# Dense queries and first expert products as three rounded products, from weights split during the prompt attention

## The chip, the cores and the metric

The kernel runs on one core of one Trainium2 chip. The metric is the device time of one execution in microseconds. TensorE (PE), VectorE (DVE), ScalarE (ACT), GpSimd (POOL) and SyncE (SP) run programs of their own and meet through semaphores; SP issues most DMAs.

## The reference

One step of a one-layer streaming encoder in float32, on 512 prompt rows and 8 x 16 sample rows, with 1024 features:

```python
h = rmsnorm(x);  z = h @ w_in
# eight softmax heads with a forget bias and eight latent heads; causal, chunk causal; samples also over a cache
x = x + concat(attention outputs) @ w_o
h2 = rmsnorm(x)
q = rmsnorm_per_head(h2 @ w_pq)                 # 8 heads x 256
s1, s2 = q[:, :128] . sub_keys[0], q[:, 128:] . sub_keys[1]      # 128 keys each
e, g = indices and softmax of the 16 best of the pairs of the 16 best of s1 and of s2
a = peer_u[e] . h2                              # 128 of 16384 experts per row
x = x + sum(gelu(a) * g * peer_v[e])
y = rmsnorm_final(x)
```

It returns y for all rows and the new keys, values, forget logits and latents.

## The kernel before

The 640 rows are five tiles of 128. Tiles 0 to 2 (384 rows, "dense", group 0, X in tile names) are multiplied with all 16384 experts; tiles 3 and 4 (group 1, Y) gather only the rows of their chosen experts. The stages, in order of time:

- *Projections*, to about 168 us.
- *Prompt attention*: 32 entries of `PLAN`, each for a pair of heads and a query tile (n = 0 to 31, four query tiles per pair, of 4, 1, 3 and 2 key tiles). TensorE makes scores, VectorE their maximum, ScalarE the exponentials (L879 to 889), VectorE scales them (`normalise`, L1589), TensorE turns them, ScalarE copies them (`copy_transposed`, L891) and TensorE multiplies with the values. ScalarE's order is the loop at L961: exponentials of n, then the copy of n - 2. The last copy of outputs is VectorE's `copy_out` (L1598). GpSimd has no work here.
- *Output products and norms* of the three dense tiles (L1244 to 1279, `norm` L1616). TensorE turns the normed rows h2 into PSUM; ScalarE copies them to `h2T` (`copy_turned`, L916).
- *Dense query heads*, eight of them (L1359), each with one sample's attention. `queries` (L1281) makes two chunks of eight f32 products of 384 columns; then key scores on TensorE, and on VectorE the best 16 of each (`half_choices`) and, every second head, the pairs (`pair_choices`). The weights come per head (1 MB, `load_query_weights`, L484) into two buffers.
- *Gates*, an order written by hand in `later()` (L388), which all engines walk: 48 turns that build the dense gates and write them to DRAM, with the queries of the sample tiles and, between them, twelve of sixteen "products ahead" (`multiply_ahead`, L1394: eight f32 products of 384 columns of a key block with h2; the block is loaded at L573, the result goes by `aout` to DRAM). The other four follow after `fold_rows` (L1386), which puts x into six PSUM banks. SP issues `first_loads` (L564), what the main loop starts with, during the last ones.
- *Main loop* over 128 expert blocks, from about 784 us. A key block is rounded by ScalarE to `float32r` (`uh`), VectorE subtracts that from the block (`ul`), and three passes uh x hh, uh x hl, ul x hh (L1446 to 1450) take the place of one f32 product. hh is ScalarE's rounding of h2T (L983), hl the rest (L1836), made by VectorE just before the loop.

SP's program around the change: after the forget logits' loads (about 138 us) it waits for the first scores (L513), then loads the output weights (four blocks of 1 MB), the x rows and gffn; it waits for all attention outputs (L519) and loads keys and query weights; then per head, behind `pq_done`, the next query weights and sample keys and values.

```python
for n_ in range(FIRST + 2):                    # ScalarE, L961
    if n_ < FIRST:
        exponentials(n_)
    if n_ >= 2:
        copy_transposed(n_ - 2)
for k in range(KD):                            # TensorE, L1294 (L1398 alike)
    last = mm(out[:, c], x.wpq[h % 2][:, k, c * P:(c + 1) * P], x.h2T[:, k, :], start=(k == 0), stop=(k == KD - 1))
```

Of the kernel before, what the change touches and what calls it, by code (L numbers as in the profile page):

```python
# [2 lines left out]

# [4 lines left out]
F32 = mybir.dt.float32  # L8
# [43 lines left out]
TURNS = NTD // PART  # L52
LAST_ORDER = [*range(TD, T), *range(TD)]
AHEAD = TG * GI
BEHIND = 4
IN_LOOP = STEPS - 1

# [44 lines left out]
def peer_step_kernel(nc, t_in, t_out):  # L102
# [4 lines left out]
    with ExitStack() as ctx:  # L107
# [89 lines left out]
        def group(g):  # L197
# [3 lines left out]
            def run(block, skip=0):  # L201
# [13 lines left out]
                tile("x2" + tag, [P, n, D]), tile("h2T" + tag, [P, KD, n * P], at="h2TY" if g else "hl"),  # L215
                [tile(f"wpq{tag}{k}", [P, KD, 2 * P]) for k in range(2)],
# [19 lines left out]
        eidx = tile("eidx", [P, TG * SEL], U32)  # L236

# [21 lines left out]
        ua = [tile(f"ua{k}", [P, KD, P], at=("ub0", "uh0")[k]) for k in range(2)]  # L259
# [5 lines left out]
        ahead = nc.dram_tensor("first_products", [AHEAD, P, NTD], F32, kind="Internal").ap()  # L265
        ps = ctx.enter_context(nc.psum_tensor("ps", [P, 8, 512], F32))
# [36 lines left out]
        hh_ready, hl_ready = sem("hh_ready"), sem("hl_ready")  # L303
# [21 lines left out]
        ss3_ready, rt4_ready, y_ready, y_stored = (  # L325
            sem(n) for n in ("ss3_ready", "rt4_ready", "y_ready", "y_stored"))
# [23 lines left out]
        def probabilities(n, x):  # L350
            return prob[:, (2 * n + x) % 6] if n < FIRST else probS[:, x]

# [87 lines left out]
        def _(sp):  # L440
# [45 lines left out]


# [34 lines left out]
            for h in range(2):  # L522
                load_query_weights(0, h)
# [5 lines left out]
            load_out_weights(1, range(2))  # L529
            for h in range(2, PH):  # L530
                sp.wait_ge(pq_done, h - 1)
                load_query_weights(0, h)
                load_keys(h)
                if h > 2:
                    load_values(h - 1)
            sp.wait_ge(pq_done, PH)
# [35 lines left out]
            def load_ahead(a):  # L572
                ld(ua[a % 2][:].rearrange("p k e -> p (k e)"), t_in["peer_uT"][STEPS * a]).then_inc(ua_loaded[a % 2], 16)  # L573

            load_ahead(0)
            for stage_, x in later():
                if stage_ == "scores" and x + 2 < PH:
                    sp.wait_ge(pq_done, PH + x + 1)
                    load_query_weights(1, x + 2)
                elif stage_ == "ahead":  # L580
                    if x + 1 < AHEAD:
                        if x >= 1:
                            sp.wait_ge(ahead_done, x)
                        load_ahead(x + 1)
                    sp.wait_ge(ahead_copied, x + 1)
                    ld(ahead[x], aout[:]).then_inc(ahead_stored, 16)
                    if x == AHEAD - BEHIND + 1:
# [38 lines left out]
        def _(pool):  # L626
# [163 lines left out]
        def _(act):  # L790
# [125 lines left out]
            def copy_turned(t):  # L916
                g, at = (0, t) if t < TD else (1, t - TD)
                for q in range(2):
                    act.wait_ge(h2t_done, 2 * t + q + 1)
                    A(GR[g].h2T[:, 4 * q:4 * q + 4, at * P:(at + 1) * P],  # L920
                      ps[:, 4 + q].rearrange("p (c k) -> p c k", c=4), ACT.Copy).then_inc(h2t_copied, 1)
# [61 lines left out]
            for t in range(TD):  # L983
                cols = slice(t * P, (t + 1) * P)
                A(hh[:, :, cols], GR[0].h2T[:, :, cols], ACT.Copy).then_inc(hh_ready, 1)
# [60 lines left out]
            for u, t in enumerate(LAST_ORDER[:TG]):  # L1046
                act.wait_ge(ss3_ready, u + 1)
                A(small[:, 45 + t:46 + t], small[:, 40 + t:41 + t], ACT.Sqrt, scale=1.0 / D,
                  bias=eps_col[:, 0:1]).then_inc(rt4_ready, 1)
            for t in range(TD):  # L1050
                if t < TD - 1:
                    act.wait_ge(dense_done, (TD - 1) * (TG * GI - 1) + t + 1)
                else:
# [4 lines left out]
                  bias=eps_col[:, 0:1]).then_inc(rt4_ready, 1)  # L1058

        @block.tensor  # L1060
        def _(pe):
# [208 lines left out]
            def transpose_h2(t):  # L1270
                pe.wait_ge(h2_ready, t + 1)
                src = h2X[:, t % 2] if t < TD else h2Y[:, t - TD]
                for q in range(2):
                    if t >= 1:
# [720 lines left out]
```

## Time and profile before

| | us |
|---|---|
| three runs | 1813.36, 1816.78, 1815.34 (median 1815.34) |
| profiled execution | 1816.99 |
| its span, first to last instruction | 1815.0 |
| TensorE, VectorE, GpSimd, ScalarE busy | 1719.6, 1550.9, 1073.6, 733.9 |

All times of the trace are of the profiled execution, in microseconds from the span's start. Busy times of TensorE overlap from one product to the next, so the rate of products is read from their starts. "Idle before, <-X" says how long an engine stood before an instruction and what ended it.

### The profile page before, as it was taken

What the parts mean: (1) busy time and instruction counts of PE and PEld (TensorE: products, weight loads), DVE (VectorE), ACT (ScalarE), POOL (GpSimd) and SP (SyncE); (2) the same over time, 40 slices, a digit from 0 to 9 for tenths busy, and PEclk for the clock granted to TensorE, in tenths of its full rate; (3) what the DMA queues carried; (4) which work ended last, traced back from release to release, by engine and by line L of the source; (5) the groups of instructions that cost most, each with busy time, mean ns of one, the idle gap of its engine ahead of it and who ended that gap; (6) DMA issues with size and microseconds to landing.
All of it is one profiled execution on the core that took longest, in us unless ns stands there. A gap on an engine that the chain in (4) does not pass through costs nothing.

```text
span 1815.0 us, 27614 instructions
## 1 busy us (share of the span) xinstructions
PE 1719.6 (95%) x8865; PEld 1417.0 (78%) x8865; DVE 1550.9 (85%) x3258; ACT 733.9 (40%) x1199; POOL 1073.6 (59%) x776
## 2 busy tenths in 40 slices
PE   6998999999889989979999999999999999999997
PEld 5884654666478777768888898898889889888986
DVE  3328642488997988979999999999999999999999
ACT  5315640433244434434344434434443443444443
POOL 0013000033564755558888788888888888888883
PEclk9999999999899999989999999999999999999999
DMA  8122022432234646499999999999999999999997
GB/s 329 42 69 113 28 94 86 131 123 78 86 136 154 215 157 210 136 383 395 417 417 417 410 414 418 417 417 418 417 418 416 419 416 417 418 417 418 416 419 300
DMA packets 174412, 526.45 MB, mean 290 GB/s; under 512 B 18672, under 2 KB 56624, under 8 KB 170384
## 3 DMA queue, kind: packets, MB, share of 16 engines
q0 software_dynamic: 73728, 268.47, 36.6%
q1 hardware_dynamic: 75856, 232.05, 33.1%
q10 hardware_dynamic: 24768, 25.17, 4.0%
q8 instruction: 33, 0.54, 0.1%
q14 instruction: 27, 0.22, 0.0%
HBM read 491.63 MB, written 33.98 MB: 290 GB/s over the span
## 4 chain that ended last, share of the span: by engine, by line
PE 36%; DVE 25%; issue 13%; POOL 11%; DMA 7%; ACT 6%; POOLq 0%; DVEq 0%; ACTq 0%; SPq 0%
DVE ubuf L1857 7%; DMA ubuf<-in_peer_u,ix 6%; PE ps L1295 6%; POOL ubuf L706 5%; POOL vbuf L706 5%; PE ps L1399 4%; PE ps L1342 4%; DVE x2Y L1878 3%; PE ps L1428 3%; DVE ul L1472 3%; PE ps L1264 2%; DVE x2Y L1882 2%; PE ps L1095 2%; PE ps L1096 2%; PE ps L1097 2%
## 5 line engine op out<-in xcount | busy, mean ns | idle before, releaser
L706 POOL DMA_INDIRECT ubuf<-in_peer_u,ix x256 | 432.6, 1690 | 115.4 <-issue 100.4
L706 POOL DMA_INDIRECT vbuf<-in_peer_v,ix x256 | 362.9, 1418 | 77.9 <-issue 77.6
L1446 PE MATMUL ps<-hh,uh 128*128 128x384 f32 x896 | 301.5, 336 | 5.7 <-ACT uh L1028 5.7
L1857 DVE SCALAR_TENSOR_TENSOR ubuf<-ubuf,h2Y 128x1024 f32<-128x1024 f32 x256 | 302.9, 1219 | 4.3 <-DMA ubuf<-in_peer_u,ix 4.2
L1447 PE MATMUL ps<-hl,uh 128*128 128x384 f32 x896 | 301.7, 337 | 0.0
L1428 PE MATMUL ps<-vh,acth 128*128 128x512 f32 x768 | 243.4, 398 | 9.4 <-DVE actl L1472 9.3
L1428 PE MATMUL ps<-vl,acth 128*128 128x512 f32 x768 | 241.6, 395 | 0.0
L1428 PE MATMUL ps<-vh,actl 128*128 128x512 f32 x768 | 241.3, 395 | 0.0
L1446 PEld LDWEIGHTS ps<-hh,uh 128*128 128x128 f32 x896 | 168.9, 188 | 11.2 <-issue 6.3
L1450 PE MATMUL ps<-hh,ul 128*128 128x384 f32 x896 | 175.2, 337 | 0.0
L1447 PEld LDWEIGHTS ps<-hl,uh 128*128 128x128 f32 x896 | 169.0, 189 | 4.8
L1428 PEld LDWEIGHTS ps<-vh,acth 128*128 128x128 f32 x768 | 142.4, 189 | 38.0 <-DVE actl L1472 14.8
L1428 PEld LDWEIGHTS ps<-vl,acth 128*128 128x128 f32 x768 | 145.0, 189 | 34.4
L1428 PEld LDWEIGHTS ps<-vh,actl 128*128 128x128 f32 x768 | 145.0, 189 | 34.2
L1044 ACT ACTIVATE acth<-actv 128x384 fp32r<-128x384 f32 x128 | 67.4, 526 | 249.7 <-DVE actv L1871 249.7
L1882 DVE SCALAR_TENSOR_TENSOR x2Y<-vbuf,wts,x2Y 128x1024 f32 x128 | 163.3, 1276 | 0.0
L1878 DVE SCALAR_TENSOR_TENSOR x2Y<-vbuf,wts,x2Y 128x1024 f32 x128 | 163.3, 1276 | 0.0
L1036 ACT ACTIVATE gelu<-dots 128x2 f32<-128x2 f32 x128 | 26.1, 204 | 335.3 <-DVE ubuf L1857 335.3
L1450 PEld LDWEIGHTS ps<-hh,ul 128*128 128x128 f32 x896 | 158.3, 188 | 0.0
L1472 DVE TENSOR_TENSOR vl<-vb,vh 128x1024 fp32r<-128x1024 f32 x128 | 157.0, 1226 | 0.0
L737 POOL TENSOR_SCALAR asel<-iota,i1T,gT 128x128 f32<-128x128 f32 x96 | 113.2, 1188 | 69.2 <-PE ps L1342 60.9
L1472 DVE TENSOR_TENSOR ul<-ub,uh 128x1024 fp32r<-128x1024 f32 x112 | 136.5, 1219 | 4.4 <-ACT uh L1028 2.8
(362 smaller groups left out, 3022.7 us busy)
## 6 DMA issues: line engine op xcount, KB each, us to landing
vb<-in_peer_v SPq DMA_DIRECT2D x129, 512.0 KB, 6.6
ub<-in_peer_uT SPq DMA_DIRECT2D x113, 512.0 KB, 7.0
gbuf<-gate_matrix SPq DMA_DIRECT2D x68, 384.0 KB
gate_matrix<-stage ACTq DMA_DIRECT2D x12, 2048.0 KB, 8.2
wpqX<-in_wpq SPq DMA_DIRECT2D x8, 1024.0 KB, 5.0
wpqY<-in_wpq SPq DMA_DIRECT2D x8, 1024.0 KB, 5.6
ua<-in_peer_uT SPq DMA_DIRECT2D x16, 512.0 KB, 4.6
w_oX<-in_w_o SPq DMA_DIRECT2D x4, 1024.0 KB, 7.9
```

The lines of the kernel that those rows point to most:

```text
L706: nc.gpsimd.indirect_dma_start(out=dst[slot][:, e, :], out_offset=None, in_=t_in[table], in_offset=bass.IndirectOffsetOnAxis(ix[:, group, ...
L737: ins = nc.gpsimd.tensor_scalar(asel[:, k % RING, j], iota[:], i1T[:, tok:tok + 1], gT[:, tok:tok + 1], ALU.is_equal, ALU.mult)
L1295: last = mm(out[:, c], x.wpq[h % 2][:, k, c * P:(c + 1) * P], x.h2T[:, k, :], start=(k == 0), stop=(k == KD - 1))
L1342: last = mm(ps[:, 6 + half, j * P:(j + 1) * P], bsel[:, k % RING, tok], asel[:, k % RING, tok], start=True, stop=True)
L1428: ins = mm(ps[:, 2 * d + half], a[:, d * P:(d + 1) * P], v[:, half * 512:(half + 1) * 512], start=False, stop=ends_turn and n == 2, skip_g ...
L1446: mm(ps[:, 6 + slot, 0:NTD], uh[slot][:, k], hh[:, k], start=(k == 0), stop=False)
L1447: mm(ps[:, 6 + slot, 0:NTD], uh[slot][:, k], hl[:, k], start=False, stop=False)
L1450: last = mm(ps[:, 6 + slot, 0:NTD], ul[s][:, k], hh[:, k], start=False, stop=(k == KD - 1))
L1472: V.tensor_tensor(low, full, high.bitcast(F32), ALU.subtract).then_inc(done, 1)
L1857: ins = V.scalar_tensor_tensor(out=ubuf[s][:, e], in0=ubuf[s][:, e], scalar=1.0, in1=row(h2Y), op0=ALU.mult, op1=ALU.mult, accum_out=dots[ ...
L1878: V.scalar_tensor_tensor(out=row(x2s), in0=vbuf[s][:, 0], scalar=wts[:, s, 0:1], in1=row(x2s), op0=ALU.mult, op1=ALU.add).then_inc(half_do ...
L1882: V.scalar_tensor_tensor(out=row(x2s), in0=vbuf[s][:, 1], scalar=wts[:, s, 1:2], in1=row(x2s), op0=ALU.mult, op1=ALU.add).then_inc(acc_don ...
```

## The change

ScalarE and GpSimd split 32 pieces of 128 x 1024 numbers during the prompt attention: 16 of the query weights (two per head) and the sixteen first key blocks. SP loads a piece into one of three slots, ScalarE rounds it, GpSimd subtracts (in place), and SP stores both parts to DRAM tensors. The slots lie where x's dense rows and the first block of output weights come later, so those two loads wait for all stores. The dense h2T is copied from PSUM as rounded numbers straight to hh; VectorE subtracts hh from PSUM for hl after each norm. Dense queries and products ahead become three passes of eight products each, with the rests loaded apart (queries: one buffer; products ahead: one buffer for the first twelve, two for the last four). The third dense tile of x goes to DRAM and comes back before the fold, as its place takes key rests. The old hh copies and hl subtractions go, with TensorE's wait for them ahead of the loop.

```diff
+PIECE = 1024
+QUERY_PIECES = PH * KD * 2 * P // PIECE
+PIECES = QUERY_PIECES + AHEAD
+SPLIT_SLOTS = 3
...
+            def load_rounded_weights(h):
+                ld(GR[0].wpq[h % 2][:].bitcast(F32).rearrange("p k c -> p (k c)"), query_parts[0][h]).then_inc(wpq_loaded[h % 2], 16)
+            def load_weight_rests(h):
+                ld(wpql[:].bitcast(F32).rearrange("p k c -> p (k c)"), query_parts[1][h]).then_inc(rests_loaded, 16)
...
-            sp.wait_ge(s_done, 1)
-            sp.wait_ge(qs_ready, 3)
-            sp.wait_ge(ncs_ready, 1)
-            load_out_weights(0, range(4))
+            flat_queries = t_in["wpq"].rearrange("h p k c -> h p (k c)")
+            first_keys = [t_in["peer_uT"][STEPS * a] for a in range(AHEAD)]
+            for p in range(PIECES + 2):
+                if p >= 2:
+                    sp.wait_ge(piece_rest, p - 1)
+                    sp.wait_ge(piece_stored, 32 * (p - 2))
+                    for half, to in zip((piece_hi, piece_lo), piece_of(list(zip(query_parts, key_parts)), p - 2)):
+                        ld(to, half[(p - 2) % SPLIT_SLOTS][:].bitcast(F32)).then_inc(piece_stored, 16)
+                if p < PIECES:
+                    ld(piece[p % SPLIT_SLOTS][:], piece_of([(flat_queries, first_keys)], p)[0]).then_inc(piece_loaded[p % 2], 16)
+                if p == 5:
+                    sp.wait_ge(s_done, 1)
+                    sp.wait_ge(qs_ready, 3)
+                    sp.wait_ge(ncs_ready, 1)
+                    load_out_weights(0, range(1, 4))
+                    ld(gffn[:], t_in["gffn"]).then_inc(gffn_loaded, 16)
+            sp.wait_ge(piece_stored, 32 * PIECES)
+            load_out_weights(0, range(1))
             load_rows(0)
-            ld(gffn[:], t_in["gffn"]).then_inc(gffn_loaded, 16)
             sp.wait_ge(o_copied, PAIRS)
...
+            ld(third_rows, GR[0].x2[:, 2]).then_inc(third_moved, 16)
             for h in range(2, PH):
                 sp.wait_ge(pq_done, h - 1)
-                load_query_weights(0, h)
+                load_weight_rests(h - 1)
+                load_rounded_weights(h)
...
+            for p in range(PIECES):
+                s = p % SPLIT_SLOTS
+                pool.wait_ge(piece_rounded, p + 1)
+                nc.gpsimd.tensor_tensor(piece_lo[s][:], piece[s][:], piece_hi[s][:].bitcast(F32), ALU.subtract).then_inc(piece_rest, 1)
...
+            def round_piece(p):
+                s = p % SPLIT_SLOTS
+                act.wait_ge(piece_loaded[p % 2], 16 * (p // 2 + 1))
+                A(piece_hi[s][:], piece[s][:], ACT.Copy).then_inc(piece_rounded, 1)
+            pieces = iter(range(PIECES))
             for n_ in range(FIRST + 2):
                 if n_ < FIRST:
                     exponentials(n_)
                 if n_ >= 2:
                     copy_transposed(n_ - 2)
+                for p in itertools.islice(pieces, 2 if n_ % 4 == 0 else 1):
+                    round_piece(p)
...
+            def rounded_queries(h, c, out):
+                cols = slice(c * P, (c + 1) * P)
+                w_hi, w_lo = GR[0].wpq[h % 2], wpql
+                for k in range(KD):
+                    mm(out, w_hi[:, k, cols], hh[:, k], start=(k == 0), stop=False)
+                if h > 0:
+                    for k in range(KD):
+                        mm(out, w_hi[:, k, cols], hl[:, k], start=False, stop=False)
+                if c == 0:
+                    pe.wait_ge(rests_loaded, 16 * (h + 1))
+                for k in range(KD):
+                    last = mm(out, w_lo[:, k, cols], hh[:, k], start=False, stop=(h > 0 and k == KD - 1))
+                if h == 0:
+                    if c == 0:
+                        pe.wait_ge(h2_split, 2 * TD)
+                    for k in range(KD):
+                        last = mm(out, w_hi[:, k, cols], hl[:, k], start=False, stop=(k == KD - 1))
+                return last
...
                 for k in range(KD):
-                    last = mm(ahead_bank(a), ua[a % 2][:, k], GR[0].h2T[:, k], start=(k == 0), stop=(k == KD - 1))
+                    mm(ahead_bank(a), ua[a % 2][:, k], hh[:, k], start=(k == 0), stop=False)
+                    mm(ahead_bank(a), ua[a % 2][:, k], hl[:, k], start=False, stop=False)
+                pe.wait_ge(ual_loaded[rest_slot(a)], 16 * rest_count(a))
+                for k in range(KD):
+                    last = mm(ahead_bank(a), ual[rest_slot(a)][:, k], hh[:, k], start=False, stop=(k == KD - 1))
...
+            def split_normed(t):
+                for q in range(2):
+                    part = (slice(None), slice(4 * q, 4 * q + 4), slice(t * P, (t + 1) * P))
+                    dve.wait_ge(h2t_copied, 2 * t + q + 1)
+                    V.tensor_tensor(hl[part], normed_bank(t, q).rearrange("p (c k) -> p c k", c=4), hh[part].bitcast(F32),
+                                    ALU.subtract).then_inc(h2_split, 1)
             norm(0)
             norm(1)
+            split_normed(0)
             norm(2)
+            split_normed(1)
+            split_normed(2)
```

## Rows read from the trace of the kernel before

**Rows 1.** The page, part 2: busy share of the DMA engines in 40 slices

```profile
DMA  8122022432234646499999999999999999999997
```

**Rows 2.** Windows: stretch and its length, then busy time (count) by engine, granted clock, DMA

```profile
168.90:259.90 91.00, 80.25 (x666) 52.35 (x664) 57.94 (x175) 56.80 (x162) 0.00 (x0) 1.00 0.17 70
...
380.50:419.00 38.50, 36.35 (x217) 23.79 (x217) 35.09 (x177) 15.02 (x29) 17.05 (x19) 0.94 0.39 127
602.00:664.00 62.00, 60.36 (x353) 49.64 (x352) 56.89 (x181) 29.29 (x37) 41.47 (x37) 1.00 0.53 183
...
172.00:176.00 4.00, 3.38 (x31) 2.62 (x30) 2.79 (x9) 3.38 (x10) 0.00 (x0) 1.00 1.01 426
...
104.00:105.00 1.00, 1.00 (x9) 1.00 (x8) 0.00 (x0) 0.00 (x0) 0.00 (x0) 1.00 1.03 387
...
302.00:309.50 7.50, 3.21 (x18) 2.40 (x16) 3.90 (x5) 2.57 (x5) 0.31 (x1) 0.78 0.00 0
```

**Rows 3.** DMA issues: transfer, queue, count, size of one, us to landing

```profile
out_y<-yout SPq DMA_DIRECT2D x5, 512.0 KB, 2.7
```

**Rows 4.** Groups by line and shape: count, busy us, mean ns, idle before

```profile
L985 ACT ACTIVATE hh<-h2TX 128x1024 fp32r<-128x1024 f32 x3 | 2.9, 1042 | 0.0
...
L678 POOL TENSOR_TENSOR onehot2X<-onehot2X 128x768 f32<-128x768 f32 x4 | 8.6, 2142 | 0.3
...
L678 POOL TENSOR_TENSOR onehotX<-onehotX 128x768 f32<-128x768 f32 x3 | 5.4, 1796 | 0.2
...
L675 POOL TENSOR_TENSOR onehot2Y<-onehot2Y,i16fY 128x1024 f32<-128x1024 f32 x4 | 13.1, 3273 | 34.8 <-DVE onehot2Y L1711 34.8
...
L1624 DVE TENSOR_TENSOR x2X<-x2X,ps 128x1024 f32<-128x1024 f32 x3 | 3.7, 1222 | 33.8 <-PE ps L1264 33.8
```

**Rows 5.** Timelines of ScalarE and VectorE: start, duration, what, idle before

```profile
170.17 0.20 ACT L888 ACTIVATION_READ_ACCUMULATOR prob<-ps,stat 128x1 f32 x1
...
235.56 0.81 ACT L903 ACTIVATE probT<-ps 128x768 f32<-128x768 f32 x1
...
259.62 0.28 DVE L1605 COPY oTY<-ps 128x128 f32<-128x128 f32 x1
...
502.30 0.29 ACT L913 ACTIVATE small<-small,eps_col 128x1 f32<-128x1 f32 x1 [9.92 <-DVE small L1629]
```

**Rows 6.** The chain of waits: f32 chunks (x16 for 8 products), a rounded block

```profile
342.20 5.16 PE ps L1295 x16
...
548.26 5.16 PE ps L1399 x16
...
811.16 0.17 PE ps L1446
...
813.96 1.40 PE ps L1450 x8
```

**Rows 7.** VectorE's waits, 308 to 510 and 508 to 775 us; its timeline

```profile
DVE stat L1592 <- ACT probS L888: 13.2, 5, 3.7
...
DVE bsel L1743 <- PE ps L1342: 24.5, 8, 5.1
...
402.89 0.17 DVE L1592 RECIPROCAL stat<-stat 128x2 f32<-128x2 f32 x1 [2.40 <-ACT probS L888]
```

**Rows 8.** The way into the main loop: chain, and VectorE's timeline

```profile
776.95 16.49 DMA gbuf<-gate_matrix
...
778.93 3.50 DVE L1472 TENSOR_TENSOR hl<-h2TX,hh 128x1024 fp32r<-128x1024 f32 x3 [6.37 <-PE ps L1399]
784.44 1.23 DVE L1472 TENSOR_TENSOR ul<-ub,uh 128x1024 fp32r<-128x1024 f32 x1 [2.02 <-ACT uh L1028]
```

**Rows 9.** Timelines of VectorE and GpSimd: the same two scalings, alone and beside GpSimd

```profile
330.10 0.63 DVE L1595 TENSOR_SCALAR probS<-probS,stat 128x272 f32<-128x272 f32 x2
...
386.84 2.60 DVE L1595 TENSOR_SCALAR probS<-probS,stat 128x272 f32<-128x272 f32 x2
...
383.95 3.45 POOL L675 TENSOR_TENSOR onehotX<-onehotX,i16fX 128x1536 f32<-128x1536 f32 x1
```

More of the change, by code:

```diff
@@ L214, in group @@
                 [tile(f"w_o{tag}{k}", [P, 2, D]) for k in range(4)],
-                tile("x2" + tag, [P, n, D]), tile("h2T" + tag, [P, KD, n * P], at="h2TY" if g else "hl"),
-                [tile(f"wpq{tag}{k}", [P, KD, 2 * P]) for k in range(2)],
+                tile("x2" + tag, [P, n, D]), tile("h2TY", [P, KD, n * P]) if g else None,
+                [tile(f"wpq{tag}{k}", [P, KD, 2 * P], F32 if g else F32R) for k in range(2)],
                 tile("pq" + tag, [P, 2, n * P]), tile("pq2" + tag, [P, 2, n * P]),
@@ L236, in peer_step_kernel @@
         eidx = tile("eidx", [P, TG * SEL], U32)
+        wpql = tile("wpqh", [P, KD, 2 * P], F32R)
+        piece = [tile(f"piece{k}", [P, PIECE], at="x2X", skip=8 * PIECE * k) for k in range(SPLIT_SLOTS)]
+        piece_lo = [tile(f"piece_lo{k}", [P, PIECE], F32R, at="x2X", skip=8 * PIECE * k) for k in range(SPLIT_SLOTS)]
+        piece_hi = [tile(f"piece_hi{k}", [P, PIECE], F32R, at="x2X", skip=8 * PIECE * k + 4 * PIECE) for k in range(SPLIT_SLOTS)]
         gT, i1T, i2T = (tile(n, [P, NTD], at="selT", skip=4 * NTD * k) for k, n in enumerate(("gT", "i1T", "i2T")))
@@ L258, in peer_step_kernel @@
         dots, gelu, wts = (tile(n, [P, PER, GROUP], at="dgw", skip=32 * (k + 1)) for k, n in enumerate(("dots", "gelu", "wts")))
-        ua = [tile(f"ua{k}", [P, KD, P], at=("ub0", "uh0")[k]) for k in range(2)]
+        ua = [tile(f"ua{k}", [P, KD, P], F32R, at=("ub0", "uh0")[k]) for k in range(2)]
+        ual = [tile("ual0", [P, KD, P], F32R, at="x2X", skip=8 * D), tile("ual1", [P, KD, P], F32R, at="wpqY1", skip=4 * D)]
+        x2_third = tile("x2_third", [P, D], at="wpqY1")
         aout, gah = tile("aout", [P, NTD]), tile("gah", [P, 2, NTD])
@@ L351, in probabilities, with piece_of, rest_slot, rest_count @@
             return prob[:, (2 * n + x) % 6] if n < FIRST else probS[:, x]
+        def piece_of(parts, p):
+            h, half = divmod(p, 2)
+            cols = slice(half * PIECE, (half + 1) * PIECE)
+            return [a[h][:, cols] if p < QUERY_PIECES else b[p - QUERY_PIECES] for a, b in parts]
+        def rest_slot(a):
+            return 0 if a < AHEAD - BEHIND else (a - AHEAD + BEHIND) % 2
+        def rest_count(a):
+            return sum(rest_slot(e) == rest_slot(a) for e in range(a + 1))
+        def normed_bank(t, q):
+            return ps[:, (4, 6, 4, 4, 4)[t] + q]
         def late_query_cols(h):
@@ L521, in _ @@
             ld(keysT[:], t_in["keysT"]).then_inc(keys_loaded, 16)
-            for h in range(2):
-                load_query_weights(0, h)
+            load_rounded_weights(0)
+            load_weight_rests(0)
+            load_rounded_weights(1)
             for b in range(2):
@@ L579, in _ @@
                     load_query_weights(1, x + 2)
+                elif stage_ == "scores" and x == PH - 1:
+                    sp.wait_ge(pq_done, 2 * PH)
+                    ld(x2_third[:], third_rows).then_inc(third_moved, 16)
                 elif stage_ == "ahead":
@@ L1277, in transpose_h2 @@
                         k = 4 * q + c
-                        last = tr(ps[:, 4 + q, c * P:(c + 1) * P], src[:, k * P:(k + 1) * P], ident[:])
+                        last = tr(normed_bank(t, q)[:, c * P:(c + 1) * P], src[:, k * P:(k + 1) * P], ident[:])
                     last.then_inc(h2t_done, 1)
@@ L1293, in queries @@
                         between()
+                    if g == 0:
+                        last = rounded_queries(h, c, out[:, c])
+                        continue
                     for k in range(KD):
@@ L1835, in _ @@
             dve.wait_ge(ahead_done, AHEAD)
-            for t in range(TD):
-                cols = slice(t * P, (t + 1) * P)
-                low_part(hl[:, :, cols], GR[0].h2T[:, :, cols], hh[:, :, cols], hh_ready, t + 1, hl_ready)
             for first, count in ((actl_ready, 1), (vl_ready, 1), (g_used, 2), (ga_ready, 2), (acc_done, PER)):
```

54 lines of the change are left out of this document (35 added, 19 removed).

## The prediction

> **What bounds the kernel now.** I read the page first, then the windows by stage, the chain of waits, and inside the stages the timelines. The page's slices [rows 1] show the kernel's two halves: the DMA engines are full from the 18th slice (771 us) on, where the main loop is made ready and runs, and have room before. The edits lie before it, so I take the loop as unchanged and ask only when it starts.
>
> Prompt attention runs from 168.9 to 259.9 us: TensorE is busy 80.25 of 91.00, ScalarE 56.80, VectorE 57.94, GpSimd 0 and DMA a mean 70 GB/s [rows 2]. So GpSimd and the DMA engines have room, ScalarE has 34 us. In the dense query heads TensorE is busy 36.35 of 38.50, among the gates 60.36 of 62.00, with VectorE at 35.09 and 56.89 [rows 2]: TensorE sets the pace there, VectorE is close behind.
>
> **The split in the attention.** There are 32 pieces (16 of query weights, 16 of keys), each 512 KB. A piece is loaded, rounded by ScalarE, subtracted by GpSimd, and both parts are stored: 0.524 MB in, 1.049 MB out, 1.573 MB in all on SP's one queue. 32 pieces are 50.3 MB. Loads reach 426 GB/s and stores 387 GB/s when the queue is full [rows 2]; 91 us at 426 hold 38.8 MB. The traffic doesn't fit under the attention as it stands, and this decides the forecast.
>
> It can't hide elsewhere, as ScalarE's order ties the attention to it. The rounding of a piece stands in ScalarE's program between two pairs' exponentials: two in every fourth iteration, one in the others, so pieces 0 and 1 follow n = 0 and pieces 30 and 31 follow n = 24. While ScalarE waits for a piece, the next exponentials, the copies of turned probabilities, and behind them VectorE's maxima and TensorE's scores stand still.
>
> *The loop of one piece.* SP loads piece p only after it has issued the stores of p-2; for that GpSimd must have subtracted p-2, and the stores of p-3 must have landed. A 512 KB store lands 2.7 us after its issue [rows 3]; at 387 GB/s 1.36 of it is data, 1.34 fixed. Two stores: 1.34 + 2.71 = 4.05 us. The load behind them: 4.05 + 1.23 = 5.3. Rounding costs 1.04 us (the like copy of 128x1024, [rows 4]). The subtraction has no row: two-operand additions of 768 columns on GpSimd took 2.14 and 1.80 us, so 1024 give 2.4 to 2.9; the multiplication of 1024 with a broadcast operand took 3.27 [rows 4]. I take 2.6, as the additions are nearest, and 3.3 as the upper end. With 0.2 for the handovers the round trip is 5.3 + 1.04 + 2.6 + 0.2 = 9.1 us. Two pieces share it (p waits for p-2), so 4.55 per piece by the trip, 4.05 by the stores; the DMA time alone is 3.94. I take **4.5 us per piece**.
>
> The Trainium skill (DMA: Bandwidth & Descriptors, Anatomy of one DMA) puts a DMA, measured there as issued by GpSimd, at about 2.0 us fixed plus bytes over 436 GB/s, the fixed part mostly the receipt of the write, heaviest with HBM as target. By it the two stores would be 4.4 us, the trip 9.5, and my sum 5 us higher; the store's row bears out a shorter fixed part.
>
> *The sum.* The first exponentials end at 170.4 [rows 5]; rounding and subtraction of piece 0 end at 174.0, when piece 2 is loaded. Pieces 3 to 31 follow: 29 x 4.5 = 130.5. At p = 5 SP also loads three blocks of output weights and gffn, 3.67 MB, in the same queue: 8.6 us at 426 GB/s, hidden today [rows 2]. So piece 31 is issued at 313.1, lands 5.3 later and is rounded by 319.5. Today that point of ScalarE's program (the copy behind n = 24's exponentials) ends at 236.4, and the last copy of attention ends at 259.9 [rows 5]: 23.5 us still to run. The attention ends at 343.0 in place of 259.9: **+83.1 us**. ScalarE's 32 x 1.04 = 33 us and GpSimd's 32 x 2.6 lie inside that wait.
>
> Behind the pieces SP waits for all stores, then loads w_o's first block and the x rows: about 322.1 + 4.05 + 3.8 + 3.7 = 333.7, before 343.0. The cover is the attention's tail of 23.5 us; were the pieces later in that tail, output products would wait for it.
>
> Bounds: nothing but data at 426 GB/s from 174.0 on gives 50.9 MB, 119.5 us, an end near 319.5, +60. With 3.3 for the subtraction and ScalarE a microsecond late at each piece the trip is 10.8, 5.4 per piece, +109. A stretched attention leaves TensorE busy under half the time; where it was busy 3.21 of 7.50 us its granted clock averaged 0.78, so part of that stretch ran at 1.2 GHz in place of 2.4 [rows 2]. I take 0, and up to +8 for the range.
>
> **Dense products.** Eight f32 products of 384 columns take 5.16 us, for queries and products ahead alike; the loop's 24 rounded ones take 4.20 (811.16 to 815.36) [rows 6]. So 0.96 us is saved per chunk, 16 chunks of each kind: 15.4 us each on TensorE, 31 at most.
>
> Queries: heads 0 and 1 are on the chain whole, of the later six every second one (the pair's choices on VectorE cover the other). VectorE waits 13.2 us for exponentials in this stage, 2.40 in a middle pair [rows 7], so 1.9 per head goes through. Five heads give 9.6; less about a microsecond for handovers: **-8.5**. Bounds 4 and 15.4.
>
> Products ahead: twelve stand among the gates. VectorE waits 24.5 us for TensorE there [rows 7], enough for 12 x 0.96 = 11.5; in the stretch where VectorE and GpSimd lead, one or two are lost: **-9**. The last four follow the fold back to back and now want 1 MB of keys each in 4.2 us. Three of them precede the gates' load, 2.9 us, but the DMA engines are full while that load runs for 16.49 us [rows 8]: **-2**. Bounds for all sixteen: 6 and 16.
>
> **Small parts.** The six subtractions that make hl out of PSUM cost 0.65 us each (half of a 1024-wide addition out of PSUM, 1.22 [rows 4]). VectorE makes them while it waits for output products and then for the first query, and TensorE does two of three passes first: 0, at most 1.3. The old ones, 3.50 us, ended at 782.4 and VectorE then waited 2.02 us for ScalarE [rows 8]: 0 for their removal. The rounding copies, 2.9 us [rows 4], stood before a wait of ScalarE of 9.92 [rows 5]: 0. The rests of the query weights (1 MB per head, loaded once the head before last is done) are wanted after 2.8 us of passes, with the head's scores and the sample's attention queued behind TensorE's wait; the gap is over 5 us: 0, up to 1 per head. The rests of the first twelve key blocks are loaded as soon as the block before is copied, with gates and a head between: 0. The third row tile's trip to DRAM is two 512 KB transfers far ahead of the fold: 0.
>
> **Sum:** 1816.99 + 83.1 - 8.5 - 9 - 2 = 1880.6 on the profiled execution (span 1815.0); the median of the runs shown is 1.65 lower: **1879 us**.
>
> **Rivals.** (1) *The queue paces.* If subtraction and handovers are shorter, the data alone set 4.0 us per piece: 14.5 us less, 1864. For it: the queue is 3.94 of my 4.5. Against: the trip has no slack to spare.
>
> (2) *A slower trip.* VectorE's two scalings took 0.63 us alone and 2.60 while GpSimd multiplied [rows 9]; the stretched attention puts each pair's scalings beside a subtraction. If that, or ScalarE's own work, holds the trip at 10.8, it is 5.4 per piece: 26 us more, 1905. Against: a pair's scalings have a whole iteration before ScalarE needs their result.
>
> The Trainium skill (SBUF — State Buffer, Who interferes with whom) says that GpSimd and a VectorE operation that takes both ports exclude each other for a whole instruction, the first to start winning. The 2.60 us agree; by that rule a subtraction could also be the one to wait, some 0.3 us for each scaling.
>
> (3) *The other side: faster.* The mechanism is stores and loads passing the DMA engines side by side, without sharing their time. Place: SP's queue between 174 and 260. Then ScalarE alone paces the attention: 56.80 / 8 + 5 x 1.04 = 12.3 us for four pairs that now take 11.4, +6 over 25 pairs, so 1815.3 + 6 - 19.5 = 1802. It decides from 2.3 us per piece down (174.0 + 8.6 + 6.4 + 23.5 + 29 x 2.3 = 279.2, where the products pay for the delay); that is 684 GB/s. Against it: no window of this trace exceeds 426.
>
> (4) *It doesn't do what it says:* the products stay off the path, because VectorE takes over at once. With gains of 6 in all: 1893. VectorE's 35.09 of 38.50 us [rows 2] speak for it, its waits [rows 7] against.
>
> **How the numbers follow.** Forecast 0.55 (1865 to 1893 by 4.2 to 4.8 us per piece, and the gains' bounds), rival (1) 0.14, (2) 0.17, (3) 0.04, (4) 0.10. The range 1846 to 1908 takes in (1), (2) and (4), and leaves out the extremes of both bounds together and (3). A measurement tells about 0.2% from no change, 3.6 us. Only (3) or both favourable bounds at once come near that: faster 0.05, same 0.01, slower 0.94.
>
> **What would show it.** In the changed profile: ScalarE idle before the rounding line, ended by the piece's load; piece loads 4.5 us apart; DMA near 350 GB/s from 174 to 320; attention ending near 343; eight-product chunks of 5.16 replaced by 24 products of 4.2; loop start 62 us later. Wrong if the loads come under 3 us apart, if ScalarE never waits for a piece, or if output products wait for the weights after the attention's end.

## The result and the profile after

| | before | after |
|---|---|---|
| median of four runs | 1816.06 (1813.36 to 1818.69) | 1897.47 (1896.38 to 1898.57) |
| span of the profiled execution | 1815.0 | 1896.5 |

The changed kernel is slower: ratio 1.0448, 95% interval 1.0435 to 1.0461, or 81.4 us. The prediction said 1879, range 1846 to 1908.

The starts of five instructions that both traces have show where the time went (TensorE's and VectorE's timelines, us):

| | before | after | later by | change in the stage ahead of it |
|---|---|---|---|---|
| first output product | 260.05 | 362.80 | 102.8 | attention +102.8 |
| first sample query | 519.74 | 616.13 | 96.4 | dense queries -6.4 |
| fold | 752.54 | 839.33 | 86.8 | gates and twelve products -9.6 |
| first accumulation of the main loop | 794.20 | 876.39 | 82.2 | last four products, start -4.6 |
| end | 1815.0 | 1896.5 | 81.5 | main loop -0.7 |

The page of the changed kernel, part 2, against [rows 1]: TensorE and the DMA engines in 40 slices.

```profile
PE   6996566899888999888999999999999999999998
...
DMA  8022989626422567569999999999999999999997
```

The DMA engines are now eight to nine tenths busy in slices five to seven as well (190 to 332 us), and TensorE falls to five and six tenths there. Windows of the changed kernel (columns as in [rows 2]): attention as far as all of it holds pieces, and 90 us from its middle.

```profile
168.90:340.00 171.10, 98.58 (x504) 59.25 (x503) 65.22 (x141) 75.40 (x162) 74.00 (x32) 0.67 0.87 304
```
```profile
215.00:305.00 90.00, 60.58 (x308) 36.76 (x308) 37.03 (x82) 42.30 (x91) 41.70 (x19) 0.67 0.90 314
```

No engine that computes is near full: TensorE is busy 98.58 of 171.1 us, VectorE 65.22, ScalarE 75.40, GpSimd 74.00. What does ScalarE wait for? Its groups and GpSimd's, 165 to 345 us:

```profile
L1037 ACT ACTIVATE piece_hi<-piece 128x1024 fp32r<-128x1024 f32 x32 | 33.7, 1056 | 94.6 <-DMA piece<-in_wpq 53.3 <-DMA piece<-in_peer_uT 41.4
```
```profile
L787 POOL TENSOR_TENSOR piece_lo<-piece,piece_hi 128x1024 fp32r<-128x1024 f32 x32 | 75.0, 2344 | 113.2 <-ACT piece_hi L1037 113.2
```

ScalarE stands 94.6 us ahead of roundings, every time for a piece's load, and 1.0 us for TensorE ahead of its copies of 128x1024, although the granted clock fell to 0.67. The rounding takes 1.056 us (predicted 1.04), the subtraction 2.344 (2.6). The chain of waits in the middle of the key pieces shows one trip:

```profile
278.64 5.51 DMA piece<-in_peer_uT
...
284.17 1.07 ACT piece_hi L1037
...
285.31 2.35 POOL piece_lo L787
...
287.68 0.32 SPq L558
...
288.51 5.10 DMA piece<-in_peer_uT
```

It repeats after 9.87 us here and 9.47 after that (the next load is issued at 297.98). But SP's queue also waits for something else (212 to 345 us):

```profile
SPq L556 <- DMA keys_rests<-piece_lo: 40.4, 15, 3.3
SPq L556 <- DMA query_rests<-piece_lo: 34.6, 11, 4.0
SPq L558 <- POOL piece_lo L787: 7.4, 17, 0.8
```

Before each of these 26 pairs of stores SP waits first for the stores of the piece before (L556), then, where GpSimd isn't done yet, for the subtraction (L558). The wait that ends last counts, and not the longer one: 17 times it was GpSimd's, by 0.4 us on average, nine times the stores'. So the trip leads, and the landing of the stores is close behind it. SP's timeline gives the pace: piece 7 and piece 31 are loaded at

```profile
212.37 0.79 SPq L560 DMA_DIRECT2D piece<-in_wpq  x1
...
332.22 0.79 SPq L560 DMA_DIRECT2D piece<-in_peer_uT  x1
```

119.85 us for 24 pieces, **4.99 us per piece**: 5.14 from piece 7 to the first key piece (258.63), 4.91 from there on. The DMA issues of the stage (median us to landing) say what a piece's transfers take. The second store is issued 0.36 us behind the first, so a pair of the keys lands 4.3 us after its first issue. A load is issued 0.84 behind, and lands 6.0 us after it for the keys, 6.8 for the queries:

```profile
query_rests<-piece_lo SPq DMA_DIRECT2D x16, 512.0 KB, 4.5
piece<-in_peer_uT SPq DMA_DIRECT2D x16, 512.0 KB, 5.2
keys_rounded<-piece_hi SPq DMA_DIRECT2D x16, 512.0 KB, 2.7
keys_rests<-piece_lo SPq DMA_DIRECT2D x16, 512.0 KB, 3.9
piece<-in_wpq SPq DMA_DIRECT2D x14, 512.0 KB, 6.0
```

The last pair of stores has no load ahead of it in the queue (piece 31's rounding began at 337.49, so its load had landed), and the next instruction waits for it:

```profile
341.00 0.32 SPq L558 DMA_DIRECT2D keys_rounded<-piece_hi  x1
341.36 0.43 SPq L558 DMA_DIRECT2D keys_rests<-piece_lo  x1
345.18 0.33 SPq L548 DMA_DIRECT2D w_oX<-in_w_o  x1
```

Alone, two stores take 4.2 us from the first issue.

### The profile page after: what moved, and what is told of

It reads as the page before. It is cut to its first block, busy times and chain, and to the rows that moved or that the text cites. A ratio compares the mean times of both kernels' runs of the same rounds, so it can differ in the third digit from the quotient of the medians.

```text
span 1896.5 us, 28341 instructions
## 1 busy us (share of the span) xinstructions
PE 1728.3 (91%) x9121; PEld 1476.8 (78%) x9121; DVE 1569.1 (83%) x3261; ACT 760.3 (40%) x1228; POOL 1144.1 (60%) x808
## 4 chain that ended last, share of the span: by engine, by line
DVE 23%; PE 23%; POOL 19%; issue 17%; DMA 12%; ACT 5%; SPq 1%; POOLq 1%; DVEq 0%; ACTq 0%
POOL ubuf L774 8%; POOL vbuf L774 7%; DVE ubuf L1971 6%; DMA ubuf<-in_peer_u,ix 5%; PE ps L1444 3%; DVE x2Y L1992 3%; PE ps L1378 3%; DVE ul L1579 2%; DMA query_rests<-piece_lo 2%; PE ps L1342 2%; DVE x2Y L1996 2%; DMA piece<-in_peer_uT 2%; PE ps L1173 2%; PE ps L1174 2%; PE ps L1175 2%
## 5 line engine op out<-in xcount | busy, mean ns | idle before, releaser
L774 POOL DMA_INDIRECT ubuf<-in_peer_u,ix x256 | 427.2, 1669 | 111.8 <-issue 101.1
L774 POOL DMA_INDIRECT vbuf<-in_peer_v,ix x256 | 378.6, 1479 | 78.0 <-issue 77.7
L1579 DVE TENSOR_TENSOR ul<-ub,uh 128x1024 fp32r<-128x1024 f32 x112 | 137.0, 1223 | 12.3 <-ACT uh L1106 10.8
```

What stands on the lines that cost most here:

```text
L774: nc.gpsimd.indirect_dma_start(out=dst[slot][:, e, :], out_offset=None, in_=t_in[table], in_offset=bass.IndirectOffsetOnAxis(ix[:, group, ...
L1579: V.tensor_tensor(low, full, high.bitcast(F32), ALU.subtract).then_inc(done, 1)
```

## The experiments

My theory after the result: **two clocks**. A load waits, through ScalarE, GpSimd and SP's order, for the subtraction of the piece two before (a trip of about 9.4 us, two pieces on the way, 4.7 each), and a piece's stores wait until those of the piece before have landed (I took 4.7 from the first issue; the rows above give 4.3 for the keys and more behind the slower loads of the queries). Either alone holds a piece well above 4. Its rivals: the trip alone, the landing alone, the bytes (the DMA engines 0.9 busy), or ScalarE's and VectorE's own extra work.

**Gain alone (e1).** One piece is rounded and stored; everything that the three passes read comes from it.

```diff
-            for p in range(PIECES + 2):
...
+            ld(piece[0][:], t_in["peer_uT"][0]).then_inc(piece_loaded[0], 16)
+            sp.wait_ge(piece_rounded, 1)
+            for half in range(2):
+                ld(block_q[:, half * PIECE:(half + 1) * PIECE], piece_hi[0][:].bitcast(F32)).then_inc(piece_stored, 16)
```

> The changed kernel without the split: one block is loaded, rounded and stored, and all query weights, key blocks and their rests that the three passes of the products take are read from that one block (so the products come out as others than the reference's); the transfers are as many and as large as in the changed kernel. My theory (the products gain what the changed trace shows between its milestones: queries 6.4, products among the gates 9.6, the last four 1.5, the start of the main loop 3.8 us): attention ends within 2 us of the kernel before (260), time 1793 to 1800, ratio about 0.988 to before. Rival (4) of the prediction, the products stay off the path: 1808 to 1816. If part of the gain between the milestones in the changed kernel only came from a later start (work that lay ready): 1800 to 1808.

1795.3 us, ratio 0.9882 (0.9866 to 0.9898); output products begin at 260.26. The first sample query starts at 512.6, the fold at 735.4, the first accumulation at 771.2: gains of 7.3, 10.0 and 5.9 us. My theory; the products are on the path, so rival (4) falls.

**Loss alone (e2).** The kernel before with the pieces in SP's, ScalarE's and GpSimd's programs and the two loads deferred, and nothing that uses the parts.

```diff
+                for p in itertools.islice(pieces, 2 if n_ % 4 == 0 else 1):
+                    round_piece(p)
```

> The kernel before with the split of 32 pieces added and nothing that uses its parts. My theory (the loss is the split alone, and gains and loss add up): attention ends at 361 to 365, time 1916 to 1921, ratio about 1.057 to before. If the later stages of the changed kernel were slowed by the split too, or the late loads of output weights and rows cost more than they show, it is over 1925; if the loss shrinks later, as work that waits behind the attention runs beside it, it is 1895 to 1910.

1918.17 us, ratio 1.0565 (1.0546 to 1.0584). +5.65% and, from e1, -1.18% make +4.47%; the change measured +4.48%. Loss and gain add up, and all of the loss is the split with its two late loads.

**Both clocks off (e3).** A fourth slot; the load goes ahead of the stores, and stores wait only for those of the piece two before.

```diff
-                    sp.wait_ge(piece_rest, p - 1)
-                    sp.wait_ge(piece_stored, 32 * (p - 2))
-                    ...
-                if p < PIECES:
-                    ld(piece[p % SPLIT_SLOTS][:], ...)
+                if p < PIECES:
+                    if p >= 4:
+                        sp.wait_ge(piece_stored[p % 2], 32 * ((p - 4) // 2 + 1))
+                    ld(piece[p % SPLIT_SLOTS][:], ...)
+                if p >= 2:
+                    sp.wait_ge(piece_rest, p - 1)
+                    ...
```

> The changed kernel with a fourth slot (in the place of the second block of output weights, which is loaded behind the pieces like the first). A piece is loaded ahead of the stores of the piece two before, so three pieces share a trip, and the stores no longer wait until the stores of the piece just before have landed. Theory of the two clocks (the trip of two pieces, 9.4 us, and the landing of two stores, 4.7 us, each alone hold a piece at 4.7; the queue has room): 4.0 to 4.2 us per piece, attention ends at 336 to 342, time 1870 to 1877. Theory of the full DMA engines (busy 0.87 of the stage at 304 GB/s, so full at 350 GB/s, 4.5 us per piece): attention ends at 347 to 352, time 1881 to 1887. If ScalarE's and SP's own delays hold a piece at 4.9: no change, 1895 to 1900.

1870.97 us, ratio 1.0294 (1.0276 to 1.0312); attention ends at 335.8; pieces 8 to 31 come 4.33 us apart, a little over my 4.0 to 4.2. Of the 27 us by which attention ends sooner than in the changed kernel, 15.4 come between pieces 8 and 31; 11.1 lie ahead of piece 8 (loaded at 206.22 in place of 217.31), where one block of output weights less stands in the queue too. The same 90 us as above:

```profile
215.00:305.00 90.00, 62.53 (x356) 38.67 (x354) 41.65 (x94) 48.76 (x104) 48.22 (x22) 0.72 0.98 368
```

Here the queue itself is the bound: the engines are 0.98 busy and move 368 GB/s, and 1.573 MB at 368 take 4.27 us. In the changed kernel 0.90 busy went with 314: a share of 0.9 was no full queue. The Trainium skill (DMA: Bandwidth & Descriptors, Where 436 GB/s comes from) says that DRAM binds transfers between it and SBUF at about 358 GB/s per core. The 368 of loads and stores together are near that; loads alone at 426 [rows 2] are not, so the measurement decides.

**One clock off at a time (e5, e6).** In e5 GpSimd only passes the signal on; in e6 the stores no longer wait for the landing.

```diff
-                nc.gpsimd.tensor_tensor(piece_lo[s][:], piece[s][:], piece_hi[s][:].bitcast(F32), ALU.subtract).then_inc(piece_rest, 1)
+                pool.sem_inc(piece_rest, 1)
```
```diff
-                    sp.wait_ge(piece_stored, 32 * (p - 2))
                     for half, to in ...
+                if p >= 3:
+                    sp.wait_ge(piece_stored[(p - 3) % 2], 32 * ((p - 3) // 2 + 1))
```

> The changed kernel without GpSimd's subtractions: it only passes the signal on, and the rounded part is stored in both places (so rests are the rounded parts again, and the products come out doubled). The trip of a piece loses 2.35 of 9.4 us, the stores stay. Theory of the two clocks: the stores of a piece, waited for by the next ones, still land 4.7 us after the first issue, so 4.7 to 4.8 us per piece in place of 4.95; attention ends at 354 to 360, not at 362.8. If the trip alone sets the pace (rival 2 of the prediction: subtraction and its contention with VectorE are the price): 3.6 to 4.1 per piece, attention ends at 330 to 340.

> The changed kernel with three slots as it is, but SP issues the stores of a piece without waiting until those of the piece before have landed; only the next load still waits for that. Theory of the two clocks: the trip of two pieces, 9.4 us, still gives 4.7 to 4.8 per piece, attention ends at 355 to 361. If the landing of the stores is the price: 4.0 to 4.3 per piece, attention ends at 334 to 343.

Attention ends at 353.6 and at 358.6 (output copies done; 362.7 in the changed kernel), in single runs of 1890.0 and 1893.7 us: 4.85 and 4.96 us per piece from 7 to 31. The chains of waits show which clock was left: first e5 (290 to 303 us), then e6 (290 to 310):

```profile
by line: DMA keys_rests<-piece_hi 130.4%; SPq L558 7.4%; issue 2.0%; SPq L556 0.4%
...
293.29 0.32 SPq L558
...
293.65 4.35 DMA keys_rests<-piece_hi
...
298.06 0.32 SPq L558
```
```profile
by line: DMA piece<-in_peer_uT 75.5%; POOL piece_lo L788 23.6%; SPq L557 14.1%; ACT piece_hi L1038 10.6%; issue 2.2%
```

In e5 nothing but one pair of stores after the other; in e6 no store at all, only the trip. Either clock alone, freed, gives 4 to 9 us; both together 27. The pace itself hardly moves: 0.14 us per piece in e5, 0.04 in e6. Of e5's 9 us, 4.6 come ahead of the pace, as piece 2 is loaded at 171.90 in place of 176.53. A pair of stores takes 4.7 us in e5 (293.29 to 297.99) because it isn't alone: the load issued before it is still under way (its rounding begins at 294.61). e5's last pair, with no load ahead, takes 4.0 (331.21 to 335.21).

**The order turned (e7).** With three slots, the load ahead of the stores.

```diff
                 if p >= 2:
+                    sp.wait_ge(piece_stored, 32 * (p - 2))
+                if p < PIECES:
+                    ld(piece[p % SPLIT_SLOTS][:], ...)
+                if p >= 2:
                     sp.wait_ge(piece_rest, p - 1)
-                    sp.wait_ge(piece_stored, 32 * (p - 2))
                     for half, to in ...
-                if p < PIECES:
-                    ld(piece[p % SPLIT_SLOTS][:], ...)
```

> The changed kernel with the load of a piece ahead of the stores of the piece two before, instead of behind them: with three slots the load waits for the stores just issued, and the next stores queue behind the load. Theory of the two clocks: the chain is now load and two stores in one queue, waited for as a whole, 1.34 fixed and 3.94 data by the rows before the change, 5.3 to 5.9 us per piece: slower, attention ends at 372 to 392, time 1907 to 1927. If the trip sets the pace, three pieces share it: 4.0 to 4.3 per piece, attention ends at 334 to 343.

One run, 1947.1 us; attention ends at 411.9. Slower, as the two clocks say and the trip does not, but by more than I gave it. The chain (300 to 322 us) and ScalarE's timeline hold the reason:

```profile
307.31 0.33 SPq L557
...
308.17 5.95 DMA keys_rests<-piece_lo
```
```profile
311.64 1.06 ACT L1038 ACTIVATE piece_hi<-piece 128x1024 fp32r<-128x1024 f32 x1 [3.71 <-DMA piece<-in_peer_uT]
```

Three transfers that are issued together and waited for as a whole take 6.8 us from the first issue (307.31 to 314.11), not 5.3 to 5.9. The load, ahead in an empty queue, has landed after 4.3 us (the rounding waits for it until 311.64); the stores, issued 0.38 and 0.86 behind it and landing 5.2 and 5.95 after that, come at 5.6 and 6.8. So each store behind the load costs 1.2 to 1.3 us, near the full queue's rate, and it is the load that was too cheap in my sum: 1.34 + 1.23 = 2.6.

**Almost no stores (e8).** Loads, roundings and subtractions of 32 pieces; only piece 0 is stored.

> The changed kernel with loads, roundings and subtractions of all 32 pieces, but only one piece stored; all weights, keys and rests of the three passes are read from that one (so the products come out as others). A third of the bytes is left, and the trip loses the wait in the queue behind two stores. Theory of the two clocks: the trip is load 2.7, rounding 1.06, subtraction 2.35 and about 0.8 of handovers, 6.9 us for two pieces, 3.3 to 3.5 per piece: attention ends at 305 to 315. What rival (3) of the prediction said of free transfers, ScalarE alone sets the pace: 266 to 270. By what sixteen pieces cost without a wait for any (11.6 us with the key blocks alone): 283 to 290.

```diff
-                    sp.wait_ge(piece_stored, 32 * (p - 2))
-                    for half, to in zip((piece_hi, piece_lo), piece_of(list(zip(query_parts, key_parts)), p - 2)):
-                        ld(to, half[(p - 2) % SPLIT_SLOTS][:].bitcast(F32)).then_inc(piece_stored, 16)
```

One run, 1853.1 us; attention ends at 317.7, just past my range for the trip. The chain (260 to 275 us): a trip of 7.66 us, as a load takes 3.7 to 4.1 there and not 2.7. The median of the loads with next to no stores in the queue (200 to 310 us) is 3.5, which is 0.8 more than a store:

```profile
261.07 4.11 DMA piece<-in_peer_uT
...
268.73 3.71 DMA piece<-in_peer_uT
```
```profile
piece<-in_peer_uT SPq DMA_DIRECT2D x16, 512.0 KB, 3.5
```

**The keys alone (e4).** The kernel before with the sixteen key pieces, four slots, one piece after every 5/3 iterations of ScalarE, and three passes for the products ahead; queries stay f32.

```diff
+                for p in range(PIECES):
+                    if p * 5 // 3 == n_:
+                        round_piece(p)
...
+                    if x in (3, 5, 7):
+                        t = (x - 3) // 2
+                        low_part(hl[:, :, cols], GR[0].h2T[:, :, cols], hh[:, :, cols], hh_ready, t + 1, hl_ready)
```

> The kernel before with the sixteen key blocks alone split during the attention (four slots, a piece after every 5/3 of ScalarE's iterations, 4.7 us), and the sixteen products ahead as three passes; dense queries stay f32 products, and the subtractions for hl stand among the first gates. My theory (sixteen pieces at 4.7 us fit in the attention, ScalarE's 16 roundings cost 3 to 6 us there, the products ahead gain 11 and the start of the loop 3.8): 1803 to 1809, ratio 0.994 to 0.997. If the pieces hold ScalarE as they do with 32 of them, from 174 on at 4.95 us each: attention ends 5 to 15 us later, 1808 to 1816. If the subtractions among the gates sit on VectorE's path: 3.5 us more.

1813.88 us over eleven runs, ratio 0.9983 (0.9974 to 0.9992): faster than the kernel before by 0.2%, 3 us where I expected 8 to 14. Attention ends at 271.6, +11.6 us, though the queue leaves ScalarE alone. ScalarE's roundings and VectorE's scalings, 165 to 272 us:

```profile
L1018 ACT ACTIVATE piece_hi<-piece 128x1024 fp32r<-128x1024 f32 x16 | 16.9, 1059 | 0.7 <-DMA piece<-in_peer_uT 0.7
```
```profile
L1663 DVE TENSOR_SCALAR prob<-prob,stat 128x384 f32<-128x384 f32 x16 | 12.4, 815 | 0.3
L1663 DVE TENSOR_SCALAR prob<-prob,stat 128x128 f32<-128x128 f32 x16 | 10.0, 663 | 0.3
```

**What the keys cost without a wait (e9, e10).** In e9 GpSimd rounds as well and ScalarE has no part in it; e10 is e4 without the subtractions.

```diff
+                pool.wait_ge(piece_loaded[p % 3], 16 * (p // 3 + 1))
+                nc.gpsimd.tensor_copy(piece_hi[s][:], piece[s][:]).then_inc(piece_rounded, 1)
```
```diff
-                nc.gpsimd.tensor_tensor(piece_lo[s][:], piece[s][:], piece_hi[s][:].bitcast(F32), ALU.subtract).then_inc(piece_rest, 1)
+                pool.sem_inc(piece_rest, 1)
```

> The kernel with the key blocks alone split (run e4), with GpSimd rounding the pieces as well, so that ScalarE has no part in it and the pieces run at SP's and GpSimd's pace from 154 us on (GpSimd's programs of the stage before end at 154.2). In e4 attention ended 11.6 us later though ScalarE waited for pieces 0.7 us in all. If ScalarE's 16.9 us of roundings are that cost: attention ends at 260 to 264, time 1802 to 1807. If GpSimd's instructions beside VectorE's scalings are (418 to 872 ns for 384 columns, 284 to 718 for 128): attention ends at 267 to 273, time 1808 to 1815. My forecast is between, two thirds from the contention: 1806 to 1811.

> Run e4 without GpSimd's 16 subtractions (the rounded part is stored in both places, so the products ahead come out doubled). If contention of GpSimd with VectorE is what cost 11.6 us in the attention without a wait for a piece: scalings of 384 and 128 columns back at 0.42 and 0.28 us, attention ends at 262 to 265. If ScalarE's roundings cost it: 269 to 272.

e10, one run: 1810.0 us, attention ends at 266.7, between the two theories; the scalings are back:

```profile
L1663 DVE TENSOR_SCALAR prob<-prob,stat 128x384 f32<-128x384 f32 x16 | 6.0, 418 | 0.3
...
L1663 DVE TENSOR_SCALAR prob<-prob,stat 128x128 f32<-128x128 f32 x16 | 3.9, 284 | 0.3
```

So of the 11.6 us about 5 go with the subtractions, about 7 stay with roundings and traffic. e9: 1819.86 us, ratio 1.0012 (0.9997 to 1.0028), attention ends at 273.3. There the scalings are slower in all four shapes (512 columns 904 ns, 484 in e4), and the first one comes at 177.4 in place of 170.6 before. From the first scaling to the end of attention it is 89 us before, 101 in e4, 94 in e10, 96 in e9: ScalarE's roundings and GpSimd's work beside the scalings cost about half each. My forecast for e9 (1806 to 1811) missed: the pieces begin in the stage before, and that stage ends later; which of its instructions they hold up was not tried.

**ScalarE's order (e11).** Four slots and all 32 pieces, rounded by GpSimd.

> The four-slot kernel with all 32 pieces, GpSimd rounding them as well, so no piece stands in ScalarE's program. The prediction says that the split can't run on beside later work because ScalarE's order ties the attention to it. If so: attention's own work ends at 265 to 285, the pieces run at 4.3 us from 157 on to about 305, and what waits then is the output products for the blocks of output weights in the slots' places, to about 311: time 1840 to 1850. If the attention is held by the traffic or by contention and not by ScalarE's order, its end stays near 336 and the time near 1871.

```diff
-                for p in itertools.islice(pieces, 2 if n_ % 4 == 0 else 1):
-                    round_piece(p)
```

One run, 1854.3 us, a little over my 1840 to 1850. TensorE's timeline (281 to 330 us):

```profile
281.29 2.40 PE L1304 MATMUL ps<-probT,fv 128*64 128x128 f32 x20
316.99 13.57 PE L1349 MATMUL ps<-w_oX,oTX 128*128 128x512 f32 x27 [33.29 <-DMA w_oX<-in_w_o]
```

The attention's last products now end at 283.7, and no instruction of ScalarE waits for a piece. That is still 25 us later than before, and VectorE's scalings beside GpSimd's work are slower in all four shapes (512 columns 1421 ns, 484 before). Then the output products wait 33.29 us for the weights whose place the slots hold. So it was ScalarE's order that tied the attention to the queue, and taking it away only moves the wait behind the attention, some 17 us cheaper than in e3.

**The old subtractions back (e12).** Three instructions of their size ahead of the main loop.

```diff
+            for t in range(TD):
+                part = hl[:, :, t * P:(t + 1) * P]
+                V.tensor_tensor(part, part.bitcast(F32), part.bitcast(F32), ALU.max).then_inc(h2_split, 1)
```

> The changed kernel with three instructions of VectorE of the old subtractions' size put back ahead of the main loop (each replaces hl by the larger of hl and hl, so by itself), and TensorE's wait for them. The prediction costs their removal at 0; but between the first key rest and the first accumulation the main loop's start gained 3 us that the prediction does not have. If the start waits for the gates' load and for the first rounded key block, as I read the changed trace (VectorE waits 10.47 us for ScalarE there), the three instructions cost nothing: 1896 to 1899, ratio 1.043 to 1.046. If their removal is that gain: 1900 to 1902, ratio 1.0465 to 1.048.

1897.42 us, ratio 1.0441 (1.0424 to 1.0459): they cost nothing that shows. VectorE's timeline of e12:

```profile
863.21 3.50 DVE L1956 TENSOR_TENSOR hl<-hl 128x1024 fp32r<-128x1024 f32 x3 [4.16 <-PE ps L1507]
...
875.28 0.56 DVE L1989 TENSOR_TENSOR actv<-ga,gbuf 128x384 f32<-128x384 f32 x1 [3.94 <-DMA gbuf<-gate_matrix]
```

The main loop's start waits for the gates' load, with the subtractions or without.

## Why the prediction was right in sign and 18 us short

*The cause* was the one forecast: pieces and SP's queue hold ScalarE, and so the attention. Loss +102.8 (predicted +83.1), gains -21.3 (predicted -19.5).

*The loop of one piece* is the step that failed, in its size. Loads of pieces 2 to 31 were to be issued from 174.0 to 313.1; they were from 176.53 to 332.22. In that step:

- "The load behind them: 4.05 + 1.23 = 5.3." A key's load landed 6.0 us after the first store's issue, a query's 6.8. I had given the load nothing but its data, behind the fixed part of a store; but a load by itself takes 3.5 us (e8), a store 2.7 [rows 3], and in e7 the load alone accounts for 4.3 of 6.8. The subtraction, 0.3 us shorter than forecast, gave part of it back: a trip of 9.5 to 9.9 for 9.1.
- "Two stores: 1.34 + 2.71 = 4.05 us." That holds for stores alone: the last pairs take 4.2 in the changed kernel, 4.0 in e5. What I left out is the load of the piece before, still under way: with it a pair takes 4.3 among the keys, 4.7 in e5. With a whole load ahead (e7) it takes 6.8, some 2.6 to 2.8 more than alone, where the load's data are 1.23; why was not settled.
- "I take 4.5 us per piece": 4.99. Trip (4.7 to 4.9 for the keys) and landing (4.3, at times over 5) come out so close that now one, now the other ends last, and freeing one left 4.85 or 4.96. Three of the 24 loads also held SP for 1.75 to 2.40 us at their issue, in place of 0.8 (247.85, 278.64, 307.52). How the rest is made up was not settled.
- The Trainium skill (DMA: Bandwidth & Descriptors, Anatomy of one DMA), about 2.0 us fixed and bytes over 436 GB/s, gave the estimates 4.4 for two stores and 9.5 for the trip. The trip agrees (9.5 to 9.9 among the keys); stores alone were shorter, 4.0 to 4.2 for two and 2.7 for one [rows 3], against 3.2 by that page.
- Over the 24 pieces from 7 to 31 the slower pace is 11.9 us of the 19.1 by which piece 31 was late. Of the rest, 2.5 lie at the start, 2.8 in pieces 3 to 5, and 2.0 between 5 and 7, where the output weights share the queue.

*The tail* held: 24.2 us from the last rounding (338.6) to the first output product, predicted 23.5, and it covered the late loads. *The clock* fell to 0.67, as feared, and cost nothing that shows: ScalarE's copies waited 1.0 us for TensorE.

*Dense queries* gained 6.4 (8.5 predicted): TensorE's longest waits there, for VectorE (line of `latT`), grew from 6.4 to 12.3 us, which fits VectorE taking over more of the stage than I had allowed. *Products among the gates* gained 9.6 (9). *The last four* products and the start gained 4.6, of which 2 were predicted. The first of their chunks takes 844.08 to 848.65, 4.57 us, before the next begins, and later ones wait 3.4 us in all for their rounded keys. The other 2.6 are not the removed subtractions (e12). VectorE first multiplies with the gates 36.6 us after the fold's start (875.91) where it was 41.2 before (793.72), and it waits for their load both times; why that load lands sooner was not tried.

*Rival (1)*, the queue's pace, is e3's case (4.33 us, the engines full), not this kernel's. *Rival (2)* named a trip made longer by the subtraction: it was shorter than forecast, 2.34 us. *Rival (3)* rested on a price of +6 us for ScalarE's roundings: sixteen pieces almost without a wait cost 11.6 (e4), about 5 of it by VectorE's slower scalings, so free transfers would have left little of the gain. *Rival (4)* fell with e1. "It can't hide elsewhere, as ScalarE's order ties the attention to it" held (e11).

## What to carry to other kernels

Before work is hidden under a stage, put its bytes against the stage's length: 50 MB on one queue don't fit under 91 us, whichever engine has room. For a ring of buffers work out every loop separately (slot's trip over the pieces on the way, store to store, bytes), as freeing one of two nearly equal ones gives almost nothing; and price loads and stores each by a row of their own. And an engine with no work there isn't free: GpSimd's subtractions slowed VectorE's scalings.

## What the runs showed of the hardware

- 512 KB transfers on SP's queue, from the first issue: one store 2.7 us [rows 3], one load 3.5 (e8), two stores 4.0 to 4.2 with no load ahead (last pairs of e5 and the changed kernel) and 4.7 with one under way (e5); a load and two stores issued together land after 4.3, 5.6 and 6.8 (e7); in a queue that hardly empties three take 4.33 (e3).
- The DMA engines' busy share was 0.90 at 314 GB/s and 0.98 at 368: between them lies more throughput than the share suggests.
- VectorE's scaling of 128 columns took 284 ns alone and 663 on average beside GpSimd's subtractions (e4). Those of 512 columns stayed at 484 in e4, but took 904 in e9 and 1421 in e11, where GpSimd rounds as well and runs at a pace of its own. The subtraction itself took 2.34 to 2.49 us in e4.
- The Trainium skill (SBUF — State Buffer, Who interferes with whom) calls the ports that the two engines share an exclusive lock; the scalings agree, and as far as the rows show it was mostly VectorE that waited.
